# The first high part behind each post norm of layer 0, written by VectorE from the scaled block and the old residual

### Which function is being tuned?

```python
def rms_norm(x, g):
    y = x * lax.rsqrt(jnp.mean(x * x, axis=-1, keepdims=True) + EPS)
    return y * g

for layer in range(2):
    h = rms_norm(x, g_pre_mix[layer])
    h = retention_mixer(h, ...) if layer == 0 else windowed_gqa_mixer(h, ...)
    x = x + rms_norm(h, g_post_mix[layer])          # post norm 1 (layer 0)
    h = squared_relu_mlp(rms_norm(x, g_pre_mlp[layer]), w_up[layer], w_down[layer])
    x = x + rms_norm(h, g_post_mlp[layer])          # post norm 2 (layer 0)
return x                                            # x: (1, 1024, 1024) float32
```

### Which lines change?

VectorE forms `both_gains` (post gain times next gain, 128x1) and `ahead` (the old residual block 0 times the next gain) while it would wait for the norm's root. With them it writes the high part of block 0 straight from the scaled block, before the residual itself is updated; ScalarE no longer writes that one. Block 1 of the residual is updated before block 0, and ScalarE goes by that order. In VectorE's loop the low part now stands before the next scaling. TensorE takes the high parts of blocks 0 and 1 first, then their low parts, then block 2 in two steps, and from block 3 on as before. The unused matmuls ahead of it are 9 instead of 13.

```diff
-WARM_START, WARM_SUM, WARM_COL, WARM_ROW = 14, 3, 4, 13
+WARM_START, WARM_SUM, WARM_COL, WARM_ROW = 14, 3, 4, 9
 WARM_TOKENS, WARM_UP = 15, 5
 UNIT_BEHIND = {1: ("UP", 0), 2: ("AK", 0)}
 WARM_PROBS, WARM_OUT = {}, (0, 0, 0, 0)
@@ -511,6 +511,7 @@
     col0 = sb("col0", [P, KT], f32)
     col2 = sb("col2", [P, 3], f32)
     tok = sb("tok", [P, 8], f32)
+    both_gains = sb("both_gains", [P, 1], f32)
     smin = sb("smin", [P, AG, GROUP], f32)
     row_sum = sb("row_sum", [P, AG, GROUP], f32)
     row_inv = sb("row_inv", [P, AG, GROUP], f32)
@@ -597,6 +598,7 @@
         [row_at, row_at + 4 * UNIT] + [operand0 + 4 * i * UNIT for i in (4, 5)] + [arena + 4 * i * UNIT for i in range(3)]
         + [y_at + 4 * UNIT])]
     z_tok = sb("z_tok", [P, 2, HALF], f32, y_at + 8 * D)
+    ahead = tmp[:, TMP - 1, :]
     q_tok = [t[:, :, :].rearrange("p a t -> p (a t)")[:, 0:HALF] for t in (sq, tmp)]
     sums, total, sd_tok, inv_tok, sum_x, sd_x, inv_x = (tok[:, i:j] for i, j in ((0, 2), (2, 3), (3, 4), (4, 5), (5, 6),
                                                                                (6, 7), (7, 8)))
@@ -629,6 +631,7 @@
     xs_ready, xs_summed = sem("xs_ready"), sem("xs_summed")
     mix_scaled, mix_ready = sem("mix_scaled"), sem("mix_ready")
     res_loaded, y_scaled, x_new, h_ready = sem("res_loaded"), sem("y_scaled"), sem("x_new"), sem("h_ready")
+    first_hi = sem("first_hi")
     ff_hi, ff_ready = sem("ff_hi"), sem("ff_ready")
     late_params, attn_params = sem("late_params"), sem("attn_params")
     k1_ready = sem("k1_ready")
@@ -670,7 +673,7 @@
         elif name == ("G", RH - 1, 3):
             rounded["mix", RH - 1, 3] = len(rounded) + 1
         elif name in (("N1post", "row"), ("N2post", "row")):
-            for k in range(KT):
+            for k in range(1, KT):
                 rounded[name[0], k] = len(rounded) + 1
 
     def part(k, n=P):
@@ -913,27 +916,39 @@
                     if k == KT - 1:
                         mm.then_inc(job_done, 1)
 
-                def first_block():
-                    hi, lo = cut(hT, 0)
-                    pe.wait_ge(hi_done, rounded[f"N{e}post", 0])
+                def with_hi(k):
+                    if k:
+                        pe.wait_ge(hi_done, rounded[f"N{e}post", k])
+                    else:
+                        pe.wait_ge(first_hi, e)
                     for n in ns:
                         u, = READS[n]
-                        unit_ready(u)
-                        w_hi, w_lo = unit(u, part(0))
-                        pe.matmul(bank(n)[:, 0:WIN], w_hi, hi, start=True, stop=False)
-                        pe.matmul(bank(n)[:, 0:WIN], w_lo, hi, start=False, stop=False)
-                    pe.wait_ge(h_ready, KT * (e - 1) + 1)
+                        if k == 0:
+                            unit_ready(u)
+                        w_hi, w_lo = unit(u, part(k))
+                        pe.matmul(bank(n)[:, 0:WIN], w_hi, hT[0][:, k, :], start=k == 0, stop=False)
+                        pe.matmul(bank(n)[:, 0:WIN], w_lo, hT[0][:, k, :], start=False, stop=False)
+                    if beside:
+                        beside(k, "hi")
+
+                def with_lo(k):
+                    pe.wait_ge(h_ready, KT * (e - 1) + k + 1)
                     for n in ns:
                         u, = READS[n]
-                        pe.matmul(bank(n)[:, 0:WIN], unit(u, part(0))[0], lo, start=False, stop=False)
-
-                for k in range(until):
-                    if k == 0:
-                        first_block()
-                    else:
-                        pe.wait_ge(h_ready, KT * (e - 1) + k + 1)
-                        for n in ns:
-                            block(n, k)
+                        pe.matmul(bank(n)[:, 0:WIN], unit(u, part(k))[0], hT[1][:, k, :], start=False, stop=False)
+                    if beside:
+                        beside(k, "lo")
+
+                for k in range(2):
+                    with_hi(k)
+                for k in range(2):
+                    with_lo(k)
+                with_hi(2)
+                with_lo(2)
+                for k in range(3, until):
+                    pe.wait_ge(h_ready, KT * (e - 1) + k + 1)
+                    for n in ns:
+                        block(n, k)
                     if beside:
                         beside(k)
                 for n in ns:
@@ -1186,15 +1201,25 @@
                     mm = pe.transpose(bank(n)[:, part(i)], x_res[:, 4 * half + i, part(1)], ident[:, :])
                 mm.then_inc(job_done, 1)
 
-            def value_rows(k):
+            def value_rows(k, half=None):
 
                 n = JOB["AV", 0]
                 u = READS[n][k // 4]
-                if k == 0:
+                if k == 0 and half == "hi":
                     for i in range(3):
                         start(n + i)
-                if k % 4 == 0:
+                if k % 4 == 0 and half != "lo":
                     unit_ready(u)
+                if half:
+                    w_hi, w_lo = unit(u, part(k, AG * HD))
+                    for i in range(3):
+                        dst = bank(n + i)[:, 0:AG * HD]
+                        if half == "hi":
+                            pe.matmul(dst, hT[0][:, k, part(i)], w_hi, start=k == 0, stop=False)
+                            pe.matmul(dst, hT[0][:, k, part(i)], w_lo, start=False, stop=False)
+                        else:
+                            pe.matmul(dst, hT[1][:, k, part(i)], w_hi, start=False, stop=False)
+                    return
                 for i in range(3):
                     mm = mm3(bank(n + i)[:, 0:AG * HD], cut(hT, k, part(i)), unit(u, part(k % 4, AG * HD)), k == 0,
                              k == KT - 1)
@@ -1486,10 +1511,13 @@
             def post_norm(n, form, e):
                 if form == "col":
                     return root(n, 3, 1.0 / D)
-                for k in range(KT):
-                    act.wait_ge(x_new, KT * (e - 1) + k + 1)
-                    act.activation(hT[0][:, k, :], x_res[:, k, :], ACT.Copy, scale=gains[:, 2 * e, k:k + 1]) \
-                       .then_inc(hi_done, 1)
+                for i, k in enumerate((1, 0, *range(2, KT))):
+                    act.wait_ge(x_new, KT * (e - 1) + i + 1)
+                    if k:
+                        act.activation(hT[0][:, k, :], x_res[:, k, :], ACT.Copy, scale=gains[:, 2 * e, k:k + 1]) \
+                           .then_inc(hi_done, 1)
+                    else:
+                        act.wait_ge(first_hi, e)
                     act.activation(y[:, k, :], x_res[:, k, :], ACT.Square).then_inc(xs_ready, 1)
                     if (e, k) in INSIDE:
                         unit_round(U[INSIDE[e, k]])
@@ -1822,10 +1850,15 @@
 
             def post_norm(n, form, e):
                 if form == "col":
+                    if e == 1:
+                        dve.wait_ge(res_loaded, 16)
+                    dve.tensor_tensor(both_gains[:, :], gains[:, 2 * e - 1, 0:1], gains[:, 2 * e, 0:1], ALU.mult) \
+                       .then_inc(dve_step, 1)
+                    dve.tensor_scalar(ahead, x_res[:, 0, :], gains[:, 2 * e, 0:1], None, ALU.mult).then_inc(dve_step, 1)
+                    step.n += 2
                     return factors(n, factor[:, 0:3])
                 job_ended(dve, n)
-                if e == 1:
-                    dve.wait_ge(res_loaded, 16)
+                dve.wait_ge(dve_step, step.n)
 
                 def scaled(k):
                     dve.tensor_tensor(y[:, k, :], y[:, k, :], bank(n)[:, 0:WIN], ALU.mult).then_inc(y_scaled, 1)
@@ -1837,16 +1870,24 @@
                                              op0=ALU.mult, op1=ALU.add).then_inc(x_new, 1)
 
                 scaled(0)
+                dve.wait_ge(y_scaled, KT * (e - 1) + 1)
+                dve.scalar_tensor_tensor(out=hT[0][:, 0, :], in0=y[:, 0, :], scalar=both_gains[:, :], in1=ahead,
+                                         op0=ALU.mult, op1=ALU.add).then_inc(first_hi, 1)
+                scaled(1)
+                added(1)
                 added(0)
-                scaled(1)
                 for k in range(KT):
-                    if k + 1 < KT:
+                    if k and k + 1 < KT:
                         added(k + 1)
+                    hi, lo = cut(hT, k)
+                    if k:
+                        dve.wait_ge(hi_done, rounded[f"N{e}post", k])
+                    else:
+                        dve.wait_ge(first_hi, e)
+                        dve.wait_ge(x_new, KT * (e - 1) + 2)
+                    minus(lo, x_res[:, k, :], hi, gains[:, 2 * e, k:k + 1]).then_inc(h_ready, 1)
                     if k + 2 < KT:
                         scaled(k + 2)
-                    hi, lo = cut(hT, k)
-                    dve.wait_ge(hi_done, rounded[f"N{e}post", k])
-                    minus(lo, x_res[:, k, :], hi, gains[:, 2 * e, k:k + 1]).then_inc(h_ready, 1)
                     if (e, k) in INSIDE:
```

### What did one profiled run look like?

One profiled execution on the slowest core, in us unless ns is written; L12 is line 12 of the kernel. 1 busy time (PEld: TensorE's weight loads), 2 busy tenths in 40 slices (PEclk: granted clock), 3 DMA queues, 4 the chain that ended last, 5 costly groups with the idle time before them and its releaser, 6 DMA issues.

```text
span 947.7 us, 13230 instructions; the slowest of 8 cores (945.1 to 947.7 us)
## 1 busy us (share of the span) xinstructions
PE 934.6 (99%) x5297; PEld 902.8 (95%) x5297; DVE 608.7 (64%) x836; ACT 493.8 (52%) x689; POOL 9.5 (1%) x24
## 2 busy tenths in 40 slices
PE   7999999999999999999999999999999999999997
PEld 7999999999999999999999999999999999778886
DVE  4978686658644477777577556554332357888995
ACT  5955454466423536457254455543231335779992
POOL 0002000000000000000000000000000000000000
PEclk9999999999999999999999999999999999999999
DMA  9575344333331125464321354446442339668991
GB/s 271 177 242 194 117 162 149 113 108 115 112 111 45 68 69 176 132 185 174 95 82 45 113 153 137 153 135 200 118 127 89 101 115 293 233 222 260 329 327 61
DMA packets 39660, 144.74 MB, mean 153 GB/s; under 512 B 4912, under 2 KB 5296, under 8 KB 39088
## 3 DMA queue, kind: packets, MB, share of 16 engines
q1 hardware_dynamic: 37008, 134.97, 44.8%
q0 software_dynamic: 2304, 8.39, 2.5%
q10 hardware_dynamic: 288, 0.55, 0.2%
HBM read 139.17 MB, written 4.72 MB: 152 GB/s over the span
## 4 chain that ended last, share of the span: by engine, by line
PE 96%; DVE 2%; DMA 1%; ACT 1%; SPq 0%; issue 0%; DVEq 0%
PE bank L875 26%; PE bank L877 26%; PE bank L876 26%; PE bank L1059 4%; PE bank L1060 4%; PE bank L1058 4%; DMA y<-in_x_win 1%; PE bank L1239 1%; PE bank L900 1%; PE bank L995 1%; ACT s_t L1531 1%; DVE pT_lo L1628 0%; PE bank L1294 0%; DVE y L1831 0%; PE bank L976 0%; PE bank L1028 0%
## 5 line engine op out<-in xcount | busy, mean ns | idle before, releaser
L1628 DVE TENSOR_TENSOR w_cut_lo<-w_raw,w_cut_hi 128x1024 fp32r<-128x1024 f32 x117 | 142.7, 1223 | 98.8 <-ACT w_cut_hi L1333 98.6
L1333 ACT ACTIVATE w_cut_hi<-w_raw 128x1024 fp32r<-128x1024 f32 x117 | 122.3, 1051 | 62.2 <-PE bank L877 34.2
L875 PE MATMUL bank<-h_win_hi,w_cut_hi 128*128 128x384 f32 x216 | 73.3, 339 | 0.0
L877 PE MATMUL bank<-h_win_hi,w_cut_lo 128*128 128x384 f32 x216 | 72.8, 337 | 0.0
L876 PE MATMUL bank<-h_win_lo,w_cut_hi 128*128 128x384 f32 x216 | 72.8, 337 | 0.0
L1059 PE MATMUL bank<-b_part_lo,w_cut_hi 128*128 128x384 f32 x184 | 62.1, 337 | 0.0
L1060 PE MATMUL bank<-b_part_hi,w_cut_lo 128*128 128x384 f32 x184 | 62.1, 337 | 0.0
L1058 PE MATMUL bank<-b_part_hi,w_cut_hi 128*128 128x384 f32 x184 | 62.1, 337 | 0.0
L875 PE MATMUL bank<-hT_hi,w_cut_hi 128*128 128x384 f32 x180 | 60.7, 337 | 0.4 <-DVE hT_lo L1629 0.4
L877 PE MATMUL bank<-hT_hi,w_cut_lo 128*128 128x384 f32 x180 | 60.5, 336 | 0.0
L876 PE MATMUL bank<-hT_lo,w_cut_hi 128*128 128x384 f32 x180 | 60.5, 336 | 0.0
(11 more groups left out here) (420 smaller groups left out, 2672.7 us busy)
## 6 DMA issues: line engine op xcount, KB each, us to landing
w_raw<-in_w_units SPq DMA_DIRECT2D x152, 512.0 KB, 3.8
w_extra<-in_w_units SPq DMA_DIRECT2D x26, 512.0 KB, 10.3
w_late<-in_w_units SPq DMA_DIRECT2D x25, 512.0 KB, 10.5
w_raw<-left_sums SPq DMA_DIRECT2D x16, 512.0 KB, 3.9
w_raw<-in_x_units SPq DMA_DIRECT2D x12, 512.0 KB, 4.0
x_rest_in<-in_x_rest SPq DMA_DIRECT2D x2, 1280.0 KB, 16.2
left_y<-in_x_units POOLq DMA_DIRECT2D x5, 512.0 KB, 5.2
left_sums<-left_a POOLq DMA_DIRECT2D x4, 512.0 KB, 3.1
```

Source lines behind the costliest of these rows:

```text
L875: pe.matmul(dst, stat[0], mov[0], start=first, stop=False)
L877: return pe.matmul(dst, stat[1], mov[0], start=False, stop=last)
L1333: act.activation(unit(u, slice(None))[0], raw(u), ACT.Copy, scale=1.0 if scale is None else scale) \
L1628: return dve.tensor_tensor(dst, src, hi.bitcast(f32), ALU.subtract)
```

### How fast was the old version?

| what | value |
|---|---|
| time, median of 3 runs | 950.04 us (949.97 to 950.36) |
| profiled execution: its own time | 949.5 us |
| profiled execution: span of its slowest core | 947.7 us |
| TensorE (PE) busy | 934.6 us, 99% |
| VectorE (DVE) busy | 608.7 us, 64% |
| ScalarE (ACT) busy | 493.8 us, 52% |
| chain that ended last | PE 96%, DVE 2%, DMA 1%, ACT 1% |

### What happened to the run time?

New time over old: 0.9949, so faster.

The changed kernel takes 945.09 us (944.63 to 945.93) beside 950.04 us (949.97 to 950.36) of the kernel before in the same comparison: ratio 0.9949, 95% interval 0.9937 to 0.9961. The kernel is faster by about 4.8 us (the ratio times 950.04 us), where 0.8 us was forecast, and its time lies outside the stated range of 948.2 to 950.2 us.

What follows compares the result with a forecast made beforehand. The prediction took TensorE to set the time almost everywhere. Gains of some 0.6 us behind post norm 1 and 0.2 us behind post norm 2 sum to 0.8 us, giving 949.2 us, range 948.2 to 950.2.

Steps and rivals of the forecast that it cites:

- That the change acts only behind the two post norms: Whole kernel: gains counted only behind layer 0's two post norms, summing to 0.8 us.
- The first real matmul 0.65 us sooner: Behind each post norm of layer 0: VectorE writes the high part in 0.62 us, so real matmuls start 0.65 us sooner.
- the low parts later: Behind the post norms: about 0.12 us more per block, 0.2 us at the start; block 3's low part half a microsecond later.
- The 0.45 us wait for the low part of block 1: Behind the post norms: taking two high parts first should hide TensorE's wait of 0.45 us.
- The sum at the two places, 0.6 us behind post norm 1 and 0.2 us behind post norm 2: Layer 0: gains remaining after part is given back to later low parts, together 0.8 us.
- The mis-sized term: Behind post norm 2: block 4's low part has 0.79 us slack; starting 0.6 us later leaves only 0.2 us of gain.
- That the clock could fall in the new gap: Before the second high part: 0.35 us gap halves TensorE's clock for 2.07 us per norm, giving 953.3 us; slower chance 0.04.

### Why the prediction missed, and what it had right

**That the change acts only behind the two post norms: wrong, and this is the step that failed.** The forecast summed the two places that the new code touches and came to 0.8 us; the kernel became 4.8 us faster (ratio 0.9949, 0.9937 to 0.9961). The main cause is the place of the buffers. The new 128x1 buffer takes 32 bytes per partition, and all buffers declared behind it move by as much against the cut weights declared ahead of it. With 32 unused bytes put into the kernel before, and nothing else, it took 945.01 us beside 949.24 us (ratio 0.9951, 0.9934 to 0.9968); with the whole change but `both_gains` in an unused column, so that nothing moved, 948.78 us (ratio 0.9993, 0.9984 to 1.0003).

**How the move acts.** A 384-column matmul whose weights are read from `w_cut` starts 173.3 ns after the one before it in the new layout. In the old one it was 174.6 or 176.7 ns in most jobs: 58.8 us against 57.7 us for 333 steps of one part of the mixing stage. About 2,600 matmuls of this kind run on each core, and their mean step fell from 175.3 to 173.4 ns (core 0), which makes an estimate of 5 us. On one core 3.75 us came from the 2,820 matmuls that end just ahead of post norm 1, and 1.17 us from the stretch between the UP projection and post norm 2; the last stage gave 0.7 us back (143.4 to 144.1 us), the same with the 32 bytes alone. With the 0.5 us behind post norm 1, where the new code acts, these sum to 4.7 us, close to the 4.8 us of the ratio. The 0.7 us lie in the second layer's MLP, where the roles are exchanged: activations are what is loaded into the array, and `w_cut` streams through it in 512 columns. About 160 steps of this kind went from 229.0 to 233.3 ns on every core, with the change and with the 32 bytes alone, and stayed at 229.0 ns with nothing moved.

**That it is the distance, and not either address: shown; that TensorE's own two reads meet there: argued.** With 32 bytes ahead of weights and moving operands alike, the step stayed at 176.7 ns and the kernel at 949.17 us. Moves of everything declared behind `w_cut` by 32, 64 and 128 bytes gave 945.0, 945.2 and 945.1 us, and a move by 96 bytes 952.3 us. No run moved the moving operands without the other buffers behind `w_cut`. Traffic of VectorE and ScalarE is unlikely as the cause: in the old layout the mean step was 175.5 ns while both were idle (371 steps of core 0), and 175.3 ns while VectorE cut weights. What the rule is stays open. In all these layouts the moving operands stand 192 (old, slow), 224, 0, 32 (96 bytes added, slow) and 64 bytes past a multiple of 256 from `w_cut`, and the weights in the second set of slots, `w_cut_behind`, which keep their distance of 224, had a mean step of 173.5 ns (core 0) in every one. That fits a period of 256 bytes, but a move by 256 bytes was not tried, and the first guesses, 64 and then 128 bytes, both fell.

The Trainium skill, "TensorE: Matmul & The Clock Gate", section "Step-by-step: what each phase is for", says that TensorE has two independent read ports on SBUF and that loading the next tile's weights takes no read bandwidth from the running matmul. These runs do not show what goes on at the ports; they do show that the step depends on where the two operands lie against each other, since a changed distance moved it from 176.7 to 173.3 ns. So the measurement limits the sentence: with a weight load beside each matmul, the step differed by 2% with the layout alone.

**The first real matmul 0.65 us sooner, and the low parts later: right.** VectorE now writes the first high part itself, so ScalarE is no longer in the chain ahead of the first matmul whose result is used. From the start of the scaling to that matmul it was 2.11 us and is now 1.45 us, since the high part costs VectorE the 0.62 us that the residual add cost. The 0.45 us wait for the low part of block 1 is gone, as forecast. The forecast put VectorE's low parts 0.12 us further apart for each block, because the add now directly follows the scaling that it reads; they lay 1.52 us apart and are now 1.65 us apart, and the low part of block 3 comes 0.62 us later behind the first scaling, where half a microsecond was forecast. The new TensorE wait ahead of block 3 behind post norm 1 measures 0.24 us. Behind post norm 2 there are two, 0.21 and 0.29 us ahead of blocks 3 and 4.

**The sum at the two places, 0.6 us behind post norm 1 and 0.2 us behind post norm 2: slightly high.** Behind post norm 1 the stretch went from 25.00 to 24.49 us, 0.5 us, and behind post norm 2 from 25.12 to 25.14 us, nothing. With nothing moved, the whole kernel gained 0.6 us at an interval of 1.5 us gained to 0.3 us lost. The mis-sized term is the last one. Behind post norm 2 the low part of block 4 had 0.78 us to spare (core 0: it ended at 782.31 us, and TensorE read it at 783.09 us). Counted from the first scaling it now starts 0.63 us later (10.56 us instead of 9.93 us), as forecast, and 0.15 us of the earlier start should have been left. The forecast put the wait itself at nothing: the matmul behind it starts 0.05 us after the low part ends, and the next one 0.29 us later instead of 0.17 us. These 0.17 us are about what was left.

**That the clock could fall in the new gap, while TensorE has few unused matmuls left: it did not.** TensorE's granted clock did fall to half (1.2 of 2.4 GHz) for 3.4 us at post norm 1, on 3 of the 8 cores of the changed kernel's profiled execution (between 491.8 and 497.0 us) and on 3 of the 8 of the kernel before (between 495.6 and 500.1 us). In the changed kernel it was over before the first real matmul on each of them. Those cores came to that matmul 1.5 us later than the others, in either kernel, and no core had the fall behind post norm 2. So it does not explain the difference between the two kernels.

### What carries over to other kernels?

A diff also changes the layout of memory: whoever adds a small buffer ahead of large ones moves them all, and on a kernel that is 99% TensorE a change of 2% in the step of some matmuls outweighs what the new code does. To tell the two apart, run the change with nothing moved and the move with nothing changed; each is an edit of a few lines. Compare starts of the same matmuls far from the change, since durations of overlapping matmuls and waits show almost nothing of it. And when a local edit pays several times its computed worth, look outside the edit before crediting it.

### What did the runs show of the hardware that was not expected?

- The step between two float32 matmuls of 384 columns with a weight load each is mostly one of a few values, 173.3, 174.6 or 176.7 ns averaged over 24 steps. In the mixing stage the value was the same on all eight cores in the kernels before and after: 176.7 and 173.3 ns.
- Which of them it is depends on the distance between the weights' and the moving operand's place in SBUF, in steps as small as 32 bytes: added 0 and 96 bytes were slow (949.2 and 952.3 us), 32, 64 and 128 bytes fast (945.0, 945.2 and 945.1 us).
- Matmuls of 512 columns that stream `w_cut` over activations as weights react too, but not in the same layouts: 229.0, 233.3, 228.2, 233.3 and 233.2 ns with 0, 32, 64, 96 and 128 bytes added (mean of about 155 steps, median core). Of the five, only the move by 64 bytes was fast for both kinds.
- Matmuls of 320 columns with the same weights did not react: 146.5 to 146.7 ns in every layout tried (core 0).
